# A mixture-of-experts stage that fetches each expert's weights once instead of once a block of tokens

### Which function is being tuned?

```python
def hier_moe(h, w_group, b_group, w_router, b_router, w_gate, w_up, w_down):
...
    counts = jnp.bincount(e_flat, length=MOE_EXPERTS)
    padded = (counts + MOE_BLOCK - 1) // MOE_BLOCK * MOE_BLOCK
...
    def expert_block(args):
        xblk, e = args
        return (jax.nn.silu(xblk @ w_gate[e]) * (xblk @ w_up[e])) @ w_down[e]

    yb = lax.map(expert_block, (xb, blk_exp)).reshape(-1, d)
    y_s = yb[dest] * gate_s[:, None].astype(h.dtype)
    return jnp.zeros_like(h).at[tok_s].add(y_s)
```

### What does the change do?

The output tables now place the blocks of the first, third, fifth... used expert in even block positions and those of the others in odd positions; each stream has one weight buffer, and the loop runs as many pairs as the longer stream has blocks. SyncE walks a list of used experts (number, first block position, buffer) and loads each once; a load waits for the matmuls of the last block before it in its stream, and for the landing of the same matrix of the expert before it. Experts 0 and 1 are always treated as used (a block each at least) and are loaded without knowing the counts: expert 0 behind the last chunk of the output projection's weights, expert 1 behind the output projection's last matmuls. TensorE reads, for each block, how many loads must have landed. The one-hot matrices of the router move from the arena to hT. Cut to its core:

```diff
-MAXBLK = 48
+MAXBLK = 64
...
-        R0 = 12288 + 8192
-        hot_slot = lambda t, c: AR[:, R0 + P * (2 * t + c):R0 + P * (2 * t + c) + P]
-        hot_blk = lambda t, c: AR[:, R0 + 1024 + 3 * NBT * (2 * t + c):R0 + 1024 + 3 * NBT * (2 * t + c + 1)]
+        hTf = hT[:, :, :].rearrange("p k t -> p (k t)")
+        hot_slot = lambda t, c: hTf[:, P * (2 * t + c):P * (2 * t + c) + P]
+        hot_blk = lambda t, c: hTf[:, 1024 + 3 * NBT * (2 * t + c):1024 + 3 * NBT * (2 * t + c + 1)]
...
+            uses, odd, mine, of0, of1, late = (wk(1500 + 32 * i, 32) for i in range(6))
+            dve.tensor_scalar(uses, iota32, float(AHEAD), None, ALU.is_lt)
+            dve.drain()
+            dve.tensor_tensor(nb, nb, uses, ALU.max)
+            dve.drain()
+            dve.tensor_scalar(uses, nb, 1.0, None, ALU.min)
+            dve.drain()
+            dve.tensor_tensor_scan(mine, uses, uses, 0.0, ALU.add, ALU.bypass)
+            dve.drain()
+            dve.tensor_tensor(mine, mine, uses, ALU.subtract)
+            dve.drain()
+            dve.tensor_scalar(odd, mine, 0.5, -0.25, ALU.mult, ALU.add)
+            dve.drain()
+            dve.tensor_scalar(odd, odd, 12582912.0, None, ALU.add)
+            dve.drain()
+            dve.tensor_scalar(odd, odd, -12582912.0, None, ALU.add)
+            dve.drain()
+            dve.scalar_tensor_tensor(odd, odd, -2.0, mine, ALU.mult, ALU.add)
+            dve.drain()
+            dve.tensor_tensor(of1, nb, odd, ALU.mult)
+            dve.drain()
+            dve.tensor_tensor(of0, nb, of1, ALU.subtract)
+            dve.tensor_tensor_scan(of1, of1, of1, 0.0, ALU.add, ALU.bypass)
+            dve.drain()
+            dve.tensor_tensor_scan(of0, of0, of0, 0.0, ALU.add, ALU.bypass)
+            dve.drain()
...
+            tf = wk(1000, NBT + 1)
+            dve.tensor_tensor(tf[:, NBT:NBT + 1], of0[:, 31:32], of1[:, 31:32], ALU.max)
+            dve.tensor_tensor(late, of1, of0, ALU.subtract)
+            dve.drain()
+            dve.tensor_tensor(late, late, odd, ALU.mult)
+            dve.tensor_tensor(of0, of0, nb, ALU.subtract)
+            dve.drain()
+            dve.tensor_tensor(of0, of0, late, ALU.add)
+            dve.drain()
+            dve.scalar_tensor_tensor(first, of0, 2.0, odd, ALU.mult, ALU.add)
+            dve.tensor_scalar(of1, uses, -1024.0, 1024.0, ALU.mult, ALU.add)
+            dve.drain()
+            dve.tensor_tensor(late, of1, first, ALU.add)
+            dve.tensor_scalar(blk, blk, 2.0, None, ALU.mult)
+            dve.drain()
+            dve.tensor_tensor(blk, blk, first.unsqueeze(1).to_broadcast([P, n4, 32]), ALU.add)
+            cmp_ = hTf[:, 0:NBT * 32].rearrange("p (b e) -> p b e", b=NBT)
...
-            tf = wk(1000, NBT + 1)
-            pr = wk(1100, NBT)
             dve.tensor_reduce(tf[:, 0:NBT], cmp_, AXX, ALU.add)
-            dve.tensor_scalar(pr, iota_blk, 2.0, ends[:, 31:32], ALU.mult, ALU.is_lt)
-            dve.drain()
-            dve.tensor_scalar(tf[:, 0:NBT], tf[:, 0:NBT], float(E - 1), None, ALU.min)
-            dve.tensor_reduce(tf[:, NBT:NBT + 1], pr, AXX, ALU.add)
+            dve.drain()
+            dve.tensor_scalar(tf[:, 0:NBT], tf[:, 0:NBT], 16.0, None, ALU.mult)
             dve.drain()
             dve.tensor_copy(tab[:, :], tf)
-            dve.drain().then_inc(sig("block_experts"), 1)
-            dve.tensor_tensor(st, ends, nb, ALU.subtract)
...
+            wide = Yf[:, 5120:5120 + E * 32].rearrange("p (x e) -> p x e", x=E)
+            at = wk(1700, 32)
+            lf = wk(1740, 3 * E + 1)
+            nth = lambda i: lf[:, E * i:E * i + E]
+            dve.tensor_tensor(wide, late.unsqueeze(1).to_broadcast([P, E, 32]),
+                              late.unsqueeze(2).to_broadcast([P, E, 32]), ALU.is_lt)
+            dve.drain()
+            dve.tensor_reduce(at, wide, AXX, ALU.add)
+            dve.drain()
+            for i, val in ((0, iota32), (1, first)):
+                dve.tensor_tensor(wide, at.unsqueeze(1).to_broadcast([P, E, 32]),
+                                  iota32.unsqueeze(2).to_broadcast([P, E, 32]), ALU.is_equal)
+                dve.drain()
+                dve.tensor_tensor(wide, wide, val.unsqueeze(1).to_broadcast([P, E, 32]), ALU.mult)
+                dve.drain()
+                dve.tensor_reduce(nth(i), wide, AXX, ALU.add)
+                dve.drain()
+            dve.tensor_scalar(nth(0), nth(0), float(E - 1), None, ALU.min)
+            dve.tensor_scalar(nth(1), nth(1), float(MAXBLK - 1), None, ALU.min)
+            dve.drain()
+            dve.tensor_scalar(nth(2), nth(1), 0.5, -0.25, ALU.mult, ALU.add)
...
+            dve.tensor_copy(listed[:, :], lf)
+            dve.drain().then_inc(sig("experts_listed"), 1)
...
+        AHEAD = 2
+        ARB = AR[:, :].rearrange("p (g n) -> p g n", n=4096)
+        third = lambda buf, j: ARB[:, (1 + j + 3 * buf) % 6, :]
+        third_at = lambda buf, j: ARB[:, bass.ds(3 * buf + (1 + j) if j < 2 else 3 - 3 * buf, 1), :]\
+            .rearrange("p o n -> p (o n)")
...
+        def sync_experts_ahead(sp, L):
+            if L == 0:
+                sp.wait_ge(sig("ada_used"), KT * GROUPS)
+            for x in range(AHEAD):
+                if x == 1:
+                    sp.wait_ge(sig("out_projected"), 8 * L + 8)
+                for j, name in enumerate(names):
+                    if x == 1:
+                        sp.wait_ge(lk(f"{name}_loaded", L), 16)
+                    sp.dma_start(halves(third(x, j)), rows_of_expert(a["moe_" + name][L][x:x + 1, :, :]))\
+                      .then_inc(lk(f"{name}_loaded", L), 16)
         def sync_moe(sp, L):
-            n = pairs(sp, L, "block_experts")
+            sp.wait_ge(sig("experts_listed"), L + 1)
+            n = sp.value_load(listed[0:1, 3 * E:3 * E + 1], min_val=1, max_val=E - AHEAD)
             with sp.Fori(0, n) as i:
-                for h in range(2):
-                    e = sp.value_load(tab[0:1, bass.ds(2 * i + h, 1)], min_val=0, max_val=E - 1)
-                    for j, name in enumerate(names):
-                        if j < 2:
-                            sp.wait_ge(lk("gate_up", L), 4 * i + (2 * h + j + 1))
-                        else:
-                            sp.wait_ge(lk("down", L), 2 * i + (h + 1))
-                        if h == 0 and j == 2:
-                            sp.wait_ge(lk("rows_0_loaded", L), 16)
-                        src = a["moe_" + name][L][bass.ds(e, 1), :, :]
-                        src = src.rearrange("o (q p c) n -> p (o q) (c n)", q=2, p=P)
-                        dst = wexp(h, j).rearrange("p (q c) n -> p q (c n)", q=2)
-                        sp.dma_start(dst, src).then_inc(lk(f"{name}_{h}_loaded", L), 16)
+                e = sp.value_load(listed[0:1, bass.ds(i + AHEAD, 1)], min_val=0, max_val=E - 1)
+                first = sp.value_load(listed[0:1, bass.ds(i + (E + AHEAD), 1)], min_val=0, max_val=MAXBLK - 1)
+                buf = sp.value_load(listed[0:1, bass.ds(i + (2 * E + AHEAD), 1)], min_val=0, max_val=1)
+                for j, name in enumerate(names):
+                    sp.wait_ge(lk(f"{name}_loaded", L), 16 * i + 16 * AHEAD)
+                    sp.sem_inc(sig("sync_steps"), 1)
+                    if j < 2:
+                        sp.wait_ge(lk("gate_up", L), 2 * first + (1 + j))
+                    else:
+                        sp.wait_ge(lk("down", L), first + 1)
+                    sp.sem_inc(sig("sync_steps"), 1)
+                    src = a["moe_" + name][L][bass.ds(e, 1), :, :]
+                    sp.dma_start(halves(third_at(buf, j)), rows_of_expert(src)).then_inc(lk(f"{name}_loaded", L), 16)
...
+                    loads = pe.value_load(tab[0:1, bass.ds(2 * i + h, 1)], min_val=16, max_val=16 * E)
                     pe.wait_ge(lk("turned_out", L), b + 1)
                     for j in range(2):
-                        pe.wait_ge(lk(f"{names[j]}_{h}_loaded", L), 16 * i + 16)
+                        pe.wait_ge(lk(f"{names[j]}_loaded", L), loads)
                         for k in range(KT):
                             x = xe(h)[:, P * (k % 4) + BLK * (k // 4):P * (k % 4) + BLK * (k // 4) + BLK]
                             for q in range(2):
                                 last = pe.matmul(ps[2 + j][BLK * q:BLK * q + BLK, 0:256], x,
-                                                 wexp(h, j)[:, k, 256 * q:256 * q + 256],
+                                                 third(h, j)[:, 512 * k + 256 * q:512 * k + 256 * q + 256],
                                                  start=(k == 0), stop=(k == KT - 1))
...
-                    pe.wait_ge(lk("w_down_%d_loaded" % h, L), 16 * i + 16)
+                    pe.wait_ge(lk("w_down_loaded", L), loads)
...
-                sp.wait_ge(sig("out_projected"), 8 * L + 8)
+                sync_experts_ahead(sp, L)
                 sync_moe(sp, L)
```

(65 more changed lines are left out.)

### Where does the old version spend its time?

One profiled execution on the slowest core, in us unless ns is written; L12 is line 12 of the kernel. 1 busy time (PEld: TensorE's weight loads), 2 busy tenths in 40 slices (PEclk: granted clock), 3 DMA queues, 4 the chain that ended last, 5 costly groups with the idle time before them and its releaser, 6 DMA issues.

```text
span 3101.6 us, 31531 instructions
## 1 busy us (share of the span) xinstructions
PE 2559.7 (83%) x12099; PEld 1489.3 (48%) x12099; DVE 653.4 (21%) x1486; ACT 587.8 (19%) x1215; POOL 215.2 (7%) x361
## 2 busy tenths in 40 slices
PE   7989879789999994877777759887889985777775
PEld 3553445444444443444444436645558873444443
DVE  1233341542011113000000033333242112000002
ACT  3232201453000002111111122320252011111111
POOL 5000000000000000111111100000000001111111
PEclk9989999799999996999999979999999997999997
DMA  8101102012555412999999932220212437999994
GB/s 255 55 28 48 41 1 79 3 41 83 210 195 203 156 41 90 419 419 420 421 420 420 419 123 68 66 64 27 55 41 93 152 102 284 419 419 419 420 420 163
DMA packets 191782, 605.05 MB, mean 195 GB/s; under 512 B 24074, under 2 KB 129096, under 8 KB 133840
## 3 DMA queue, kind: packets, MB, share of 16 engines
q1 hardware_dynamic: 176528, 580.07, 48.4%
q0 software_dynamic: 14336, 20.68, 1.9%
q10 hardware_dynamic: 832, 3.15, 0.3%
HBM read 605.91 MB, written 21.50 MB: 202 GB/s over the span
## 4 chain that ended last, share of the span: by engine, by line
PE 53%; DMA 29%; DVE 8%; ACT 4%; DVEq 2%; issue 2%; ACTq 2%; POOL 1%; POOLq 0%; SPq 0%
DMA arena<-in_moe_w_up_dram 28%; PE banks L1422 16%; PE banks L559 13%; PE banks L1725 4%; PE banks L561 4%; PE banks L1467 3%; PE banks L643 1%; DVE small L1076 1%; ACTq L1047 1%; ACT arena L1045 1%; PE banks L829 1%; PE banks L678 1%; PE banks L1360 1%; PE banks L1361 1%; PE banks L807 1%
## 5 line engine op out<-in xcount | busy, mean ns | idle before, releaser
L1725 PE MATMUL banks<-arena,Y 128*64 128x256 f32 x4224 | 495.4, 388 | 181.2 <-DMA arena<-in_moe_w_up_dram 101.1
L1725 PEld LDWEIGHTS banks<-arena,Y 128*64 128x64 f32 x4224 | 310.7, 139 | 392.4 <-DMA arena<-in_moe_w_up_dram 129.8
L559 PE MATMUL banks<-hT,arena 128*128 128x512 f32 (+1 forms) x1216 | 444.8, 522 | 27.4 <-ACTq L357 13.2
L559 PEld LDWEIGHTS banks<-hT,arena 128*128 128x128 f32 x1216 | 231.4, 193 | 227.0 <-issue 199.5
L1422 PE MATMUL banks<-hT,arena 128*128 128x512 f32 (+1 forms) x1024 | 337.0, 487 | 0.4 <-ACTq L357 0.4
L1422 PEld LDWEIGHTS banks<-hT,arena 128*128 128x128 f32 x1024 | 193.2, 190 | 140.8 <-issue 127.7
L1740 PE MATMUL banks<-arena,scr 128*64 128x512 f32 x1056 | 241.1, 597 | 11.8 <-ACT scr L1758 11.1
L1422 PE MATMUL banks<-Y,arena 128*128 128x512 f32 (+1 forms) x512 | 170.3, 486 | 0.0
L1769 DVE TENSOR_TENSOR scr<-scr,banks 128x256 f32<-128x256 f32 x66 | 27.8, 421 | 648.6 <-PE banks L1725 648.6
L1740 PEld LDWEIGHTS banks<-arena,scr 128*64 128x64 f32 x1056 | 80.4, 136 | 126.8 <-issue 104.1
L1422 PEld LDWEIGHTS banks<-Y,arena 128*128 128x128 f32 x512 | 97.3, 190 | 67.8 <-issue 61.2
(11 more groups left out here) (309 smaller groups left out, 2464.5 us busy)
## 6 DMA issues: line engine op xcount, KB each, us to landing
arena<-in_moe_w_gate_dram SPq DMA_DIRECT2D x66, 2048.0 KB, 27.3
arena<-in_moe_w_up_dram SPq DMA_DIRECT2D x66, 2048.0 KB, 27.5
arena<-in_moe_w_down_dram SPq DMA_DIRECT2D x66, 2048.0 KB, 27.5
arena<-in_w_in_dram SPq DMA_DIRECT2D x76, 1024.0 KB, 5.2
arena<-in_w_ada_dram SPq DMA_DIRECT2D x48, 1024.0 KB, 6.5
arena<-in_w_branch_dram SPq DMA_DIRECT2D x32, 512.0 KB, 3.4
arena<-in_w_out_dram SPq DMA_DIRECT2D x8, 1024.0 KB, 5.1
arena<-moe_outputs POOLq DMA_DIRECT2D x6, 1024.0 KB, 7.2
```

Source lines behind the costliest of these rows:

```text
L559: last = pe.matmul(bank[:, t["t0"]:], w, hT[:, k, t["t0"]:], start=(k == 0), stop=(k == KT - 1))
L1725: last = pe.matmul(ps[2 + j][BLK * q:BLK * q + BLK, 0:256], x, wexp(h, j)[:, k, 256 * q:256 * q + 256], start=(k == 0), stop=(k == KT - 1))
```

### How fast was the old version?

| what | us |
|---|---|
| median of 3 runs | 3103.74 (3100.96 to 3109.78) |
| the profiled execution | 3103.47 |
| its span in the profile | 3101.6 |
| first router matmul of layer 0 / of layer 1 (chain) | 1184.83 / 2559.89 |
| last w_gate and w_up matmuls of layer 0 / of layer 1 end (chain) | 1797.58 / 3055.13 |
| one load of 2048 KB, from issue to landing (median, w_up, 66 of them) | 27.5 |
| a short step of VectorE in the router, from start to start (1208.35, 1208.74, 1209.13) | 0.39 |
| a VectorE step over 1,024 elements in the router (L1645) | 1.22 |

### What was predicted before the run?

The prediction took weight traffic to bound the kernel where the change acts, with all DMA engines busy. Its terms, 72 + 18 - 8 - 13 = 69 us less, gave 3035 us, range 2985 to 3080.

### Faster or slower?

The kernel now needs 0.64% less time.

The changed kernel takes 3086.93 us (median of 7 runs, 3083.03 to 3097.99) against 3103.74 us. The ratio is 0.9936, 95% interval 0.9916 to 0.9957: faster, by 17 us at the medians and by 20.7 us between the two profiled spans (3101.6 and 3080.9), where 69 us less had been forecast. The profiled run of the changed kernel is the fastest of its seven, so some 4 us of the 20.7 are not in the medians.

The account below looks back on a forecast made before the run.

Parts of the forecast that it names:

- Where the time goes before the change: Expert stages: weight traffic sets the pace at 15.7 us a block, while TensorE alone needs 12.2 us.
- The added read of the load count: On TensorE in the expert blocks: reading the load count adds, by estimate, up to 1 us.
- Eight saved reloads: Experts with several blocks: 6 reloads saved in layer 0, 2 in layer 1, about 9 us each, 72 us together.
- Uneven streams: Expert loops: a pair of half empty positions costs about 26 us; half such a pair counted in all, 13 us.
- Early loads: Start of each expert stage: third load at about 1250 instead of 1259 in layer 0; 9 us a layer, 18 together.
- the longer router: Ahead of the gather: added short VectorE steps cost about 4 us a layer, 8 us together.

### Why was the prediction right in direction and wrong in size?

The direction was right: loading each expert once and the first two ahead makes the kernel faster. The size was not: 69 us were forecast, 3035 us with a range of 2985 to 3080, and 17 us came (3103.74 to 3086.93 us). The main cause is that the change removes loads but no block of TensorE work, and even adds some. 59 expert loads remain of 66, and the seven that went are 7 x 15.7 = 110 us of loading; but 66 block positions became 68. Behind 1510 us in layer 0 a position costs TensorE 12.06 us whether it holds tokens or not, and 14 to 16 us where the gathered rows are late. So the seven loads were worth only 51 us, and empty positions took 26 of these back. With one added step that evened layer 0's streams from 19 and 16 blocks to 17 and 18, same loads and two positions fewer, the kernel took 3058.45 us: uneven streams alone held back 28.5 us by the medians, more than the change had brought.

The mechanisms of the forecast were right, but one was missing and its sizes were off. Step by step, with what the traces measured:

- **Where the time goes before the change: right.** Loads set the pace, 15.7 us a block against TensorE's 12.2. In the trace of the kernel before, the 35 steps from block to block in layer 0 have a mean of 15.7 us, and TensorE takes 12.06 where it waits for nothing. The added read of the load count, put at up to 1 us a block, doesn't show: 12.06 us before and after.
- **Eight saved reloads at about 9 us each, 72 us: seven went, for 51, the largest miss.** Layer 0 lost five loads (six were expected). From the seventh block to the last its stage became 18.5 us shorter, and 44.5 us shorter with even streams, which is 8.9 us a load. That this meets the 9 us is partly luck, for the 44.5 us are what was left after GpSimd's late rows, which the forecast didn't have. Layer 1 lost two, for 6.5 us in all where 18 were counted: its one repeated block and its one empty position are its last two positions, where nothing is left to load, so each saves only the step from 15.3 to 12.06 us.
- **Uneven streams cost 13 us: measured 26.0, twice as much.** The prediction had named them, at half a pair for both layers. They came as a whole pair in layer 0. The number of pairs is the longer stream's length, which adds up the luck of where the repeated experts fall: three of the four with two blocks landed in one stream.
- **Early loads gain 18 us and the longer router costs 8, together 10: measured 5, with both terms too small.** From the end of the counting matmuls to the first expert matmul the changed kernel needs 40.6 us instead of 31.6 in layer 0 and 35.8 instead of 22.9 in layer 1: 9 and 13 us more, not 4. Still the seventh block came 4.9 us sooner in layer 0 and 0.2 in layer 1, so the early loads were worth about 14 and 13 us, 27 for 18. The router's 22 us have two parts. Wider tables (67 block columns instead of 51) and the two dozen short steps make 6.9 and 5.9 us; the forecast had counted some of the short steps and nothing for the width. The other 2.1 and 7.0 us are a wait that it didn't have, shown below.
- **A limit that the prediction didn't have: GpSimd.** It weighed DMA against TensorE only. While weights load, one gather and one scatter take GpSimd 15.6 us a position. This hid under 15.7 and came out at 12.06: six positions at late rows, and at the lower clock behind them, cost layer 0 18.9 us. With the gathers replaced by plain transfers the waits vanished and the stretch was 14.2 us shorter. Part of this is inside the 44.5 us above, so it is no further term of the sum.
- **The stretch between the layers, put at nothing without a reason: 9.5 us lost.** From layer 0's last w_down to layer 1's counting matmuls the changed kernel needs 780.4 us instead of 770.9, mostly on stages that the change doesn't touch. TensorE's granted clock is lower in parts of it. This is described below; why was not settled.

The wait in the router is for the list of experts. TensorE, ScalarE and VectorE meet at the end of the router stage, and VectorE signals that it has ended (L358) only when the list is built, though TensorE's first block doesn't need the list. Changed kernel, layer 1 (timeline):

```profile
2582.55 1.22 DVE L1714 TENSOR_TENSOR Y<-scr,consts 128x1024 f32<-128x1024 f32 x1
2582.70 2.03 POOL L1882 DMA_INDIRECT Y<-moe_rows,gi  x1 [1.48 <-issue]
...
2589.04 1.22 DVE L1719 TENSOR_REDUCE scr<-Y 128x32 f32<-128x1024 f32 x1
...
2591.86 0.21 DVE L1734 CAST listed<-scr 128x97 int32<-128x97 f32 x1
...
2592.88 1.13 PE L1805 MATMUL banks<-consts,Y 128*128 128x128 f32 x4 [14.34 <-DVEq L358]
```

The first gather lands 3.7 us after its issue, at about 2586.4 us (3.5 us in the kernel before), and TensorE turns these rows only at 2592.88, 6.5 us later, right behind the list. In layer 0 it is 2.1 us (landed at about 1243.5, turned at 1245.65). In the kernel before TensorE waits for the rows themselves at this place. Building the list behind this meeting, or leaving it out of the meeting, would by this estimate give back up to 8.6 us; no run tried it.

How much hangs on the early loads shows when they are undone: with the first two experts loaded only when the list was ready, and nothing else changed, the kernel took 3119.52 us, above the 3101.96 us of the kernel before. In the two expert stages and their routers it needs 5 us more than the kernel before; most of the rest lies between the layers.

Forecast 72 + 18 - 8 - 13 = 69. Measured: 51.0 for the reloads, 5.1 for early loads less router, 26.0 lost to uneven streams, 9.5 lost between the layers and 0.1 left over: 20.7 us between the profiled spans.

What stays open: how the limits share the last twenty positions of layer 0. With the token rows brought by plain transfers, leaving out half of w_down's matmuls as well gained only 9.8 us in that layer for 36 us of TensorE work, so loads bind there again as soon as TensorE is faster. Open is also what lowered the clock between the layers.

### What carries over to other kernels?

Where a stage moves from one limit to another, ask for the price of a unit at each limit that lies below: here 15.7 to 15.9 us by loads, 15.6 by GpSimd's indirect transfers, 12.06 by TensorE, and only the distance to the next one can be gained. When a loop's trip count is the longer of two data-dependent queues, assign work by its size (blocks) and not by its number (experts), or the empty slots eat the saving. A table that is computed ahead of a stage is part of its price: its steps have to be counted, wide ones too, and an early load is worth most where it covers them. Where engines meet between stages, all of them wait for the slowest, also for a table that none of the waiting engines needs for its first step.

### What did the runs show of the hardware?

**GpSimd's indirect transfers slow down under load.** In the changed kernel they start 7.7 to 7.9 us apart from 1600 to 1623 us, where weights load and GpSimd waits for no other engine, and 3.0 us apart with the loads paused. (The kernel before has 7.8 us between them too, but there the pace of the blocks alone would give that: two in 15.7 us.) The time from issue to landing moved alike: the changed kernel's gathers have a median of 6.7 us with extremes of 2.1 and 8.4. That one waits for the landing of the other fits these numbers and was not tested by itself.

**Issuing a gather beside wide VectorE steps takes longer, its landing does not.** In the rows shown above the issue takes 2.03 us instead of the 1.08 of the kernel before, and the landing comes 3.7 us after its start instead of 3.5.

**The clock moved in code that wasn't touched.** Busy time by stretch over the same Hyena work of layer 1, first in the kernel before:

```profile
2110.00:2155.00 45.00, 32.55 (x116) 23.33 (x116) 13.72 (x28) 1.47 (x3) 0.00 (x0) 0.90 0.00 0
```

and in the changed kernel:

```profile
2086.00:2131.00 45.00, 32.54 (x94) 22.14 (x93) 13.72 (x28) 1.08 (x2) 0.00 (x0) 0.73 0.00 0
```

The granted clock (2.4 GHz is 1.00, 1.2 GHz 0.50) is 0.73 instead of 0.90, and the lead of 24.4 us over the kernel before shrinks to 19.1 by the end of this stage and to 14.7 behind layer 1's router matmuls, which take 7.04 us instead of 4.62. In the kernel with even streams and in the one with late first loads the stretch between the layers took 782 and 787 us, and in all five kernels with the change layer 1's router matmuls took 7.04 us, so it isn't one odd run. The second of these has no early loads, so they don't cause it. Of the kernel before there is one trace only, but the mean granted clock of all its 20 runs is known: 15 of them took 3097 to 3107 us at 0.943 to 0.947, and five 3118 to 3126 us at 0.933 to 0.939. The seven runs of the changed kernel have 0.929 to 0.935. So clock alone goes with some 20 us from run to run in one and the same kernel, and the changed kernel is always found at the low end. What tips the clock was not found.

**Weights arrive at 416 to 420 GB/s** over hundreds of microseconds: 416 in the changed kernel from 1318 to 1510 us, 420 in the kernel before from 1318 to 1755 us. The Trainium skill, "DMA: Bandwidth & Descriptors", section "Where 436 GB/s comes from", puts the ceiling of the ports at 435 GB/s; the traces lie 3 to 4% under it.
